# Middle convolution tap of the second token half: from ScalarE to VectorE in channel groups 1 to 3

## The edit

VectorE makes the middle tap of the second half of the tokens in groups 1 to 3, between its three taps of the first half and those of the second half. It waits for both convolution inputs of that half, and from group 2 on for the last reader of the xc buffer. A new semaphore orders it before tap 0 of that half. ScalarE keeps the middle tap of the first half in all groups, and both halves in group 0.

```diff
@@ -269,6 +269,7 @@
     FU = sig("u_mm")
     FG = sig("g_mm")
     CV0 = sig("conv_tap2")
+    CVD = sig("conv_tap2_by_dve")
     CV = sig("conv_taps")
     XCB = sig("xcb_done")
     GTM = sig("gate_mm")
@@ -1285,8 +1286,6 @@
                     if c + 1 < 4:
                         lru_tap2(s, c + 1, 0)
                     lru_exp(s, c, 1, 0)
-                    if c + 1 < 4:
-                        lru_tap2(s, c + 1, 1)
                     lru_exp(s, c, 1, 1)
                     lru_sqrt(s, c, 1)
                 for blk in range(4):
@@ -1363,12 +1362,20 @@
                 e.tensor_copy(out=ckvT[:, tok], in_=pb[:, 512:768])
                 e.tensor_copy(out=kpeT[64:96, tok], in_=pb[64:96, 768:1024]).then_inc(*LTE.tick(s, q))
 
+            def lru_tap2(s, c, hf):
+                e.wait_ge(*FU.at(s, c, 2 * hf + 1))
+                if c >= 2:
+                    e.wait_ge(*IUX.at(s, c - 2, 1, 1))
+                i = e.tensor_scalar(out=xc[c % 2][:, hf * HT:(hf + 1) * HT].rearrange("p (a b) -> p a b", a=2), in0=PS[:, 2 * hf:2 * hf + 2, :],
+                                    scalar1=CST[:, C_CW + c * 4 + 2:C_CW + c * 4 + 3], scalar2=CST[:, C_CB + c:C_CB + c + 1], op0=ALU.mult, op1=ALU.add)
+                i.then_inc(*CVD.tick(s, c, hf))
+
             def lru_tap(s, c, hf, n):
                 k = (0, 1, 3)[n]
                 u = PS[:, 0:4, :].rearrange("p a b -> p (a b)")
                 lo, hi = hf * HT, (hf + 1) * HT
                 if n == 0:
-                    e.wait_ge(*CV0.at(s, c, hf))
+                    e.wait_ge(*(CVD if c > 0 and hf == 1 else CV0).at(s, c, hf))
                 else:
                     e.wait_ge(*CV.at(s, c, hf, n - 1))
                 if k == 3:
@@ -1658,6 +1665,7 @@
                     if c + 1 < 4:
                         for n in range(3):
                             lru_tap(s, c + 1, 0, n)
+                        lru_tap2(s, c + 1, 1)
                         lru_tap(s, c + 1, 1, 0)
                         lru_cast(s, c + 1, 0)
                         lru_tap(s, c + 1, 1, 1)
```

## The program it belongs to

```python
LRU_CONV, LRU_CONV_LEFT = 4, 2            # 4 taps; tap 2 is the middle one (no shift)
def depthwise_conv(x, w, b, left):
    k_width = w.shape[0]
    s = x.shape[1]
    xp = jnp.pad(x, ((0, 0), (left, k_width - 1 - left), (0, 0)))
    out = xp[:, 0:s] * w[0]
    for k in range(1, k_width):
        out = out + xp[:, k:k + s] * w[k]
    return out + b
...
    xc = depthwise_conv(lru_x, lru_conv_w, lru_conv_b, LRU_CONV_LEFT)
    h_sum = rg_lru(xc, ..., reverse=False) + rg_lru(xc, ..., reverse=True)
# rg_lru: r, i = sigmoid(gates(xc)); a = exp(-8 r softplus(-lam))
#         u = sqrt(1 - a*a) * i * xc; h = scan(h*a + u)
```

## Baseline

| what | value |
|---|---|
| time, median of 3 runs | 1893.27 us (1892.16 to 1895.63) |
| profiled execution: its own time | 1892.81 us |
| profiled execution: span of the slowest core | 1891.2 us (cores 1883.3 to 1891.2) |
| granted TensorE clock, both dies | 0.964 and 0.965 of full speed |
| TensorE matmuls busy | 1718.7 us (91%) |
| VectorE busy | 1267.9 us (67%) |
| ScalarE busy | 1221.0 us (65%) |
| middle tap on ScalarE (L1095), 128x1024 f32 | x16, median 1205 ns |
| other taps on VectorE (L1379) | x48, median 1283 ns |

### One profiled run, no edit

How to read it: one execution, slowest core, us unless ns; L and a number is a source line. 1 busy time by engine, 2 the same in 40 slices (tenths; PEclk the granted TensorE clock), 3 DMA queues, 4 the chain that set the end, 5 groups by cost and what they waited for, 6 DMA issues and landing times.

```text
span 1891.2 us, 34094 instructions; the slowest of 8 cores (1883.3 to 1891.2 us)
## 1 busy us (share of the span) xinstructions
PE 1718.7 (91%) x11884; PEld 869.5 (46%) x11884; DVE 1267.9 (67%) x1493; ACT 1221.0 (65%) x1377; POOL 358.0 (19%) x634
## 2 busy tenths in 40 slices
PE   4676599999999999999997667999999999999998
PEld 2322255557644444444553224555674444444443
DVE  3869973445588989844546998444457988897322
ACT  4599999999744454423536999999995444543111
POOL 3600141221211111112340004212121111110000
PEclk9878799999999999999999788999999999999999
DMA  9300051444746455437452001434474454542332
GB/s 239 58 1 0 23 117 31 110 110 115 150 51 63 55 56 63 51 88 227 149 114 69 0 23 38 101 82 106 106 155 79 52 66 51 65 53 51 130 107 98
DMA packets 201205, 156.09 MB, mean 83 GB/s; under 512 B 163792, under 2 KB 170704, under 8 KB 201040
## 3 DMA queue, kind: packets, MB, share of 16 engines
q0 software_dynamic: 109728, 47.07, 21.4%
q1 hardware_dynamic: 91312, 106.84, 20.1%
HBM read 149.02 MB, written 33.55 MB: 97 GB/s over the span
## 4 chain that ended last, share of the span: by engine, by line
PE 55%; ACT 20%; DVE 10%; issue 10%; DMA 3%; POOL 1%; ACTq 0%; DVEq 0%; SPq 0%; POOLq 0%
PE ps L875 19%; PE ps L891 14%; ACT PT L1165 11%; PE ps L779 7%; DVE acc L1544 4%; DVE acc L1540 4%; PE ps L755 4%; PE ps L828 3%; PE ps L639 2%; PE ps L627 2%; PE ps L596 1%; PE ps L662 1%; ACT acc L1197 1%; DMA w_in_f<-w_in 1%; ACT ra L1119 1%
## 5 line engine op out<-in xcount | busy, mean ns | idle before, releaser
L875 PE MATMUL ps<-hnT,wupb 128*128 128x512 bf16 x2816 | 608.8, 379 | 0.0
L1165 ACT ACTIVATE PT<-ps 128x1024 bf16<-128x1024 f32 x512 | 496.2, 1022 | 16.9 <-PE ps L779 9.8
L875 PEld LDWEIGHTS ps<-hnT,wupb 128*128 128x128 bf16 x2816 | 275.3, 98 | 330.8
L1197 ACT ACTIVATE acc<-ps,CST 128x1024 f32<-128x1024 f32 x176 | 208.6, 1199 | 192.6 <-PE ps L875 191.8
L779 PE MATMUL ps<-QT,KT 96*128 96x512 bf16 (+1 forms) x1280 | 304.7, 335 | 15.4 <-ACT PT L1165 10.3
L1540 DVE SCALAR_TENSOR_TENSOR acc<-ps,CST,acc 128x1023 f32<-128x1023 f32 (+1 forms) x176 | 225.2, 1280 | 48.7 <-ACT acc L1197 44.1
L1544 DVE SCALAR_TENSOR_TENSOR acc<-ps,CST,acc 128x1023 f32<-128x1023 f32 (+1 forms) x176 | 225.8, 1283 | 18.7 <-DVE acc L1540 0.5
L828 PEld LDWEIGHTS ps<-VA,PT 128*128 128x128 bf16 x4096 | 191.8, 97 | 95.7 <-issue 2.4
L828 PE MATMUL ps<-VA,PT 128*128 128x65 bf16 x4096 | 207.3, 193 | 0.4 <-ACT PT L1165 0.4
L1242 ACT ACTIVATE ysq<-yo 128x1024 bf16<-128x1024 f32 x32 | 33.8, 1056 | 207.2 <-DVE yo L1564 207.2
L1934 POOL DMA_DIRECT2D wupb<-w_up x88 | 78.1, 894 | 461.3 <-PE ps L875 413.0
(11 more groups left out here) (188 smaller groups left out, 2055.6 us busy)
## 6 DMA issues: line engine op xcount, KB each, us to landing
wupb<-w_up POOLq DMA_DIRECT2D x88, 256.0 KB, 6.7
xt<-x SPq DMA_DIRECT2D x32, 512.0 KB, 7.3
h1t<-x SPq DMA_DIRECT2D x32, 512.0 KB, 4.6
out<-h1t SPq DMA_DIRECT2D x32, 512.0 KB, 2.7
hr<-out SPq DMA_DIRECT2D x32, 512.0 KB, 4.7
out<-yo SPq DMA_DIRECT2D x32, 512.0 KB, 3.0
wdbA<-w_down POOLq DMA_DIRECT2D x22, 256.0 KB, 7.6
wdbB<-w_down POOLq DMA_DIRECT2D x18, 256.0 KB, 7.6
```

Of the source, the lines that this page charges most:

```text
L875: i = e.matmul(bank(part * 4 + t), wupb[j % 2][:, k, part * 128:(part + 1) * 128], hnT[:, t, k, :], start=k == 0, stop=k == 7)
L1165: e.activation(out=PT[g % 4][:, :].rearrange("p (a b) -> p a b", a=2), in_=PS[:, 2 * (g % 2):2 * (g % 2) + 2, :], func=AF.Exp).then_inc(*E ...
L1197: i = e.activation(out=acc[part][:, hf * HT:(hf + 1) * HT].rearrange("p (a b) -> p a b", a=2), in_=PS[:, part * 4 + hf * 2:part * 4 + hf * ...
```

## Forecast, written ahead of the run

VectorE's chain to each next group's first tanh was taken as the bound; losses of 1.2, 1.2, 0.8 us (first sequence) and 0.6, 0.8, 0.8 (second) sum to 5.4 us, 0.3%: 1898.7 us, range 1895.8 to 1901.0.

## Measured

Change in run time: +0.37%.

The changed kernel takes 1900.24 us (median of 7 runs), the kernel before 1893.28 us (median of 7 on the same chips). The ratio, which like every ratio here leaves out the executions that one half of the chip made longer at a lower granted clock, is 1.0037, 95% interval 1.0023 to 1.0051: slower by 7.0 us by the medians above, and by 6.8 us by those of the executions that the ratio keeps (1900.02 against 1893.27 us).

What follows compares the result with a forecast made beforehand.

Steps and rivals of the forecast that it cites:

- VectorE's chain ends last: First sequence, before the next group's first tanh: VectorE's taps and cast finish after ScalarE's work; 2.06 us cast to tanh, gapless.
- ScalarE's relief buys nothing: Groups 1 to 3: taking a middle tap of about 1.2 us off ScalarE six times gains nothing; tanh waits for VectorE.
- about 0.45 us of slack would hide part of the price in some groups: Second sequence and first sequence's group 3: VectorE's spare time before the tanh cuts the loss to 0.8 us or less.
- The price of the operation: VectorE's added middle tap: 1024 columns out of PSUM at about 1.04 ns each, about 1.22 us.
- Group 1 of the second sequence: Its period loses 0.6 us, where VectorE now waits 0.2 us for ScalarE's tap.
- Group 3 of the first sequence: Its period loses 0.8 us, because its slack is like the second sequence's.
- The way to no slowdown, an operation of 0.7 us: VectorE's added tap runs as fast as the cast, slack hides most, about 2.3 us remain: 1895.6 us.

## Afterwards

### Why the direction was right and the size too small

**The main cause.** The period of a channel group was set, within half a microsecond, by VectorE's work between the middle tap of the first half and the cast, and the change puts one more operation there. It takes 1335 ns, and the tap that reads its result starts 1.45 us after its start. The time from ScalarE's first middle tap of a group to the cast went from 9.85 to 11.30 us, the period of a group from 33.5 to 34.1 us to mostly 34.94 us, 7.0 us in six groups on core 1 (0.35 us of it lie in a gap that is not the tap's, below), and the kernel from 1893.28 to 1900.24 us. With VectorE's extra operation alone, ScalarE keeping its own, it took 1899.48 us against 1892.02 us; with ScalarE's relief alone 1891.15 us.

**That VectorE's chain ends last: right.** The prediction read it from TensorE's 7.67 us wait for the cast and the gapless 2.06 us from cast to tanh. With the tap taken off ScalarE and not given to anyone, ScalarE only waited longer: 1.23 us for the gate matmuls. The lead was small, though: before the change the tanh started 0.28 us after ScalarE's small operation ahead of it, against 0.11 us where ScalarE's chain ended last, so the two chains were within 0.2 us of each other.

**That ScalarE's relief buys nothing: right, nearly.** With 1.2 us of ScalarE's work less per group and nothing more for VectorE to make, the kernel took 0.9994 of the time before (interval 0.9983 to 1.0004), 1.1 us of some 7 us of work. What there is comes where ScalarE was last: the periods of 34.0 us went to 33.55 us.

**That about 0.45 us of slack would hide part of the price in some groups: right in the second sequence, though 0.8 us per group came close partly by luck.** Periods of 34.00 and 34.06 us grew by 0.94 and 0.88 us only, those of 33.50 us by 1.45 us, and the distance from cast to tanh did fall from 2.51 to 2.06 us. But two more parts moved in the period of 34.00 us and offset each other: ScalarE's first tap started 4.39 instead of 4.00 us behind the tanh of pair 1, and the half of the period before that tanh took 17.21 instead of 17.52 us. The slack was not a fixed property of the order: ScalarE had waited 0.62 us for an input that TensorE made at a granted clock of 0.50, the 1.2 GHz level. Which groups had it differed from core to core (from 2.06 to 2.52 us from cast to tanh).

**The price of the operation: too small, the step that failed.** The prediction took 1.2 us per group, from 512 columns out of PSUM in 689 ns. That rate is right: a plain copy of 1024 columns took 1215 ns, and 512 columns less took 533 ns off the operation (1335 to 802 ns), 1.04 ns each. By the Trainium skill, page "VectorE: DVE Perf Modes", section "Why PSUM operands drop a tier", f32 data read from PSUM gets no faster mode than one element per cycle; the copy's 1215 ns agrees. Left out were two terms. The weight and the bias are read per channel and cost 60 ns each (1276 ns with one, 1335 with two, 1215 with none). And the next tap reads the result, so it starts 0.1 us after the operation's end (122.57 against 121.12 plus 1.34), while independent neighbours overlap slightly. Together 1.45 us where 1.2 were summed, 1.5 us in six groups. That is the size of the difference between 5.4 and 7.0 us, but it does not fall evenly: group by group the measured loss was 0.1 to 0.25 us above the forecast in four of the six, and 0.5 us in the two that are taken up next.

**Group 1 of the second sequence: too small by 0.45 us, of which 0.35 us are not the tap's.** Forecast 0.6, measured 1.05 us on core 1. The half of the period that holds the taps grew by 0.70 us (17.03 to 17.73), close to the forecast: there the slack and VectorE's wait for ScalarE's tap hid part of the price. The other 0.35 us lie ahead of them, where VectorE's first scan of group 0 started 0.45 instead of 0.10 us after the product that it reads, on all eight cores. The gap was 0.45 us again when the added operation had other forms, and 0.10 us when both engines made the tap, when VectorE made half of it, and when nobody made it. Its cause stays open. The forecast had no term for it.

**Group 3 of the first sequence: too small by 0.5 us.** Forecast 0.8, measured 1.28 us on core 1. Besides the 0.25 us above, its taps began 22.58 us after the group's first tanh before and 22.89 us after the change. Before, a pair of gate matmuls ahead of them took 0.59 us at a granted clock of 1.00, against 1.01 us for such a pair at 0.50 in the changed kernel: the groups come to lie elsewhere against TensorE's two clock levels, 2.4 and 1.2 GHz. The second part is read from the two traces and was not tried by itself.

**The way to no slowdown, an operation of 0.7 us: did not happen.** Even the plain f32 copy out of PSUM took 1215 ns. With VectorE's share cut to 512 columns the operation took 0.80 us, and the kernel was still slower, 1896.2 us against 1892.02 us.

### What to carry to other kernels

Before work moves from one engine to another, follow both chains to the operation that waits for them and measure the distance from the last producer to that wait: where it is the same minimum each time (2.06 us here), that producer has no slack, whatever its busy share of the whole span is. A chain that is longer by half a microsecond in some periods and not in others may hang on TensorE's clock level, so read the slack on several cores. Price an operation by one of the same form: source memory, columns, per-channel operands, and whether the next one needs its result.

### What the runs showed that was not expected

- Each per-channel column costs VectorE about 60 ns (1215, 1276, 1335 ns for none, one, two at 1024 columns out of PSUM).
- An operation that needs its neighbour's result starts 0.1 us after that one's end (1077.57 against 1076.13 plus 1.33 in the second sequence), while an independent one starts before it (a cast of 0.68 us at 1078.77 is followed at 1079.37). Both are in the run where both engines made the tap.
- With VectorE last in every group the periods became more uniform. Leaving out the second sequence's first, 34 of the 40 periods of the eight cores were 34.9 to 35.0 us, where before they ran from 33.48 to 34.07 us. The other six were 34.56 to 34.76 us, and they are the ones in which ScalarE's first tap came 4.00 to 4.21 us after the tanh of pair 1 instead of 4.36 to 4.39 us. TensorE's clock still reaches the period there: at full clock the gate matmuls ahead of that tap take 0.59 us a pair instead of 1.01 us.
